# Prompt attention scores from split fp32r operands, with the keys stored earlier

## The chip, the cores and the metric

The kernel runs on the 8 cores of one Trainium2 chip. Every core runs the same program on its own 128 prompt tokens and one sample token; no core waits for another. The metric is the device time of the slowest core in microseconds: 360.07 us median of three runs (359.41 to 360.31).

## What is computed

One step of a decoder layer with two parallel head groups, a cross attention over 256 memory tokens and a gated MLP. The change is in the cross attention of the prompt tokens, and in the projection of its keys:

```python
def mem_kv(mem, g, w_kv):
    kv = rmsnorm(mem, g) @ w_kv
    k, v = jnp.split(kv, 2, axis=-1)
    ...

def cross_attend(h, mk, mv, w_q, w_o):
    B, L, _ = h.shape
    q = (h @ w_q).reshape(B, L, X_HEADS, X_HEAD_DIM)
    s = jnp.einsum('blhd,bmhd->bhlm', q, mk) * (X_HEAD_DIM ** -0.5)
    p = jax.nn.softmax(s, axis=-1)
    o = jnp.einsum('bhlm,bmhd->blhd', p, mv)
    return o.reshape(B, L, D_MODEL) @ w_o
```

There are 4 heads of 256 channels. The prompt's keys and values, computed here from the memory, are outputs too. The sample token attends over keys and values from a cache.

## The kernel before

Each core keeps activations with channels on the 128 partitions (blocks `[P, KB, tokens]`, KB = 8 blocks of 128 channels, NC = 129 tokens of its own, of which the last is the sample). All weights come as units of 512 KB, 128 units in all, in one fixed order: `f q i g u` (the mixer's input projection), `mk` (8 units, keys), `out` (8, output projection), `cq` (8, queries), `mv` (8, values), `co` (8, attention output), `ffn` (44), `down` (22). SP loads them into a ring of 10 buffers `raw`; a load (L325) waits until the unit that last used the buffer has been used (semaphore `used`, counted by TensorE). SP is one instruction stream in program order, so a wait ahead of one load holds the loads behind it, and all its transfers share one queue of the 16 DMA engines.

Two kinds of matmul are in use. A plain unit is multiplied in f32 (L1105), which the profile counts as two records per matmul. For the units of `f`, `i`, `mk` and `mv`, both operands are split into a high part, rounded to fp32r, and a low part, the rest; the product is the sum of three fp32r matmuls, high by high, high by low and low by high. ScalarE makes the high part of a unit (a copy, L469, into one of 6 buffers `w_hi`), VectorE the low part (a subtraction, L722, in place in the ring). Both do so in program order, at the places where `hi_upto` and `lo_upto` stand.

The stage around the change runs as follows. TensorE computes the keys unit by unit (`mem_keys`, L1265 to L1267, 24 matmuls with 256 columns each). VectorE scales each result into `kT` (`keys`, L905, eight times; semaphore `mk_evac`). Then TensorE does `out` and `cq`. VectorE makes the queries `qT` in two halves (L970, semaphore `cq_made`), each after ScalarE has made the scale `rb2` (L481, L482). TensorE does the first half of the values for the first 128 memory tokens (`mem_values(0, 0)`, L1345 to L1347), spreads the sample's query (L1358), does `mem_values(0, 1)`, then the prompt's scores (L1364: per head two f32 matmuls of `qT` with `kT`), then the transposes of the sample's score sums (L1369), `mem_values(1, 0)`, the transposes of the softmax (L1377), and `mem_values(1, 1)`.

VectorE, between these, works in this order: the sixth low part of the value weights, the product of the sample's query with the cached keys `kc` (L976) and its sum (L979, which L1369 waits for), the last two low parts, the maximum of the scores (L984), and, after ScalarE's exponentials (L645), the division (L989, which L1377 waits for).

SP's transfers in this stretch are the load of the cached keys `kc` (L368), weight loads, the load of the cached values `vc` (L370), weight loads, and the store of `kT` as the output `mem_k` (L373). ScalarE issues eight loads of down weights itself (`load_extra`, L633); the first three wait until the store of `kT` has landed (`stored`).

Of the kernel before, what the change touches and what calls it, by code (L numbers as in the profile page):

```python
# [20 lines left out]
ACT = mybir.ActivationFunctionType  # L21
F32 = mybir.dt.float32
F32R = mybir.dt.float32r
# [4 lines left out]
P = 128  # L28
D = 1024
KB = D // P  # L30
TP = 1024
NS = 8
OWN = TP // CORES
# [4 lines left out]
NC = OWN + 1  # L38
# [10 lines left out]
M = 256  # L49
XD = 256  # L50
# [46 lines left out]
def hybrid_core(nc, t):  # L97
    with ExitStack() as ctx:
# [4 lines left out]
        spot = [BASE]  # L103

        def put(name, shape, dt=F32, at=None):
            size = int(np.prod(shape[1:])) * 4
            off = spot[0] if at is None else at
            if at is None:
                spot[0] += (size + 31) // 32 * 32
            assert off + size <= TOP, (name, off + size - TOP)  # L110
            return nc.alloc_sbuf_tensor_at(name, list(shape), dt, offset=off)
# [31 lines left out]
        rb = put("rb", [P, PRE + XC])  # L143
        rt = put("rt", [P, PB + 2])
        ssq = put("ssq", [P, PB + 2])
        s_hi = put("s_hi", [P, FB, OWN], F32R, at=spot[0])
        zo = put("zo", [P, H, NC])
        fo = put("fo", [P, H, NC])
# [12 lines left out]
        b0 = spot[0]  # L161
# [6 lines left out]
        mem_hi = put("mem_hi", [P, KB, M], F32R, at=b0 + 8192)  # L168
        kpt = put("kpt", [P, PB, W], at=b0 + 16384)
        kT = put("kT", [P, KB, M], at=b0 + 16384)  # L170
        vnat = put("vnat", [P, 2, D], at=b0 + 24576)
        kc = put("kc", [P, 2, D], at=b0 + 32768)
        vc = put("vc", [P, 2, D], at=b0 + 40960)
# [29 lines left out]
        c2 = c1 + 14336  # L203
        vt = put("vt", [P, PB + 2, W], at=c2)
        xt = (put("xt0", [P, 3, D], at=c0), put("xt1", [P, 4, D], at=c2), put("xt2", [P, 2, D], at=c1))
        qT = put("qT", [P, KB, NC], at=c2)
        pr = put("pr", [P, H, XD], at=c2 + 4160)
        pT = put("pT", [P, KB, P], at=c2 + 8256)
        ps = put("ps", [P, M], at=c2 + 12352)
# [25 lines left out]
        stored = sem("stored")  # L235
# [38 lines left out]
        part_added, PARTS = vs_part, KB  # L274
        row_ss_made, ROW_SUMS = ssq_made, PB + 2
        extra_in = xt_in[0:2]
        block = ctx.enter_context(nc.Block())

        def pair_piece(n):
# [30 lines left out]
        def _(sp):  # L310
# [5 lines left out]
            def load_upto(u):  # L316

                while loaded[0] <= min(u, UNITS - 1):
                    n = loaded[0]
                    if DOWN <= n < DOWN + EXTRA:  # L320
                        loaded[0] += 1
                        continue
                    if n >= NSLOT:
                        sp.wait_ge(used, max(unit_at(ring(n) - NSLOT) + 1, 2))
                    sp.dma_start(*(pair_piece(3 + n) if n < 2 else unit(n, slice(0, KB)))).then_inc(raw_in[ring(n) % NSLOT], 16)  # L325
                    loaded[0] += 1
# [39 lines left out]
            sp.wait_ge(stored, 4 * 16)  # L366
            sp.wait_ge(ya_made, 1)
            sp.dma_start(kc[:, :, :], t["cache_k"]).then_inc(kc_in, 16)  # L368
            load_upto(FIRST["mv"] + 3)
            sp.dma_start(vc[:, :, :], t["cache_v"]).then_inc(vc_in, 16)  # L370
            load_upto(FIRST["mv"] + 7)
            sp.wait_ge(mk_evac, 8)
            sp.dma_start(t["mem_k"], kT[:, :, :]).then_inc(stored, 16)  # L373

            load_upto(FIRST["ffn"] + 3)
            sp.wait_ge(mv_evac, 4)
# [78 lines left out]
        def _(act):  # L455
            made = [0]

            def hi_upto(u):

                while made[0] < len(SPLIT) and SPLIT[made[0]] <= u:  # L460
                    m, n = made[0], SPLIT[made[0]]
                    act.wait_ge(*use_of(n))
                    if m >= 4:
                        act.wait_ge(used, m - 3 if m < 8 else max(SPLIT[m - NHIGH] + 1, 4))
                    if n < 2:
                        a, b = PIECES[3 + n]
                        act.activation(pair_hi[:, a:b, :, :], pair[:, a:b, :, :], ACT.Copy).then_inc(hi_made, 1)
                    else:
                        act.activation(w_hi[high(m)][:, :, :], raw[n % NSLOT][:, :, :], ACT.Copy).then_inc(hi_made, 1)  # L469
                    made[0] += 1  # L470
# [122 lines left out]
            for k in range(KB):  # L593
# [19 lines left out]
            step(act.activation(rn[:, :, :].rearrange("p (n h) c -> p n (h c)", n=2), pm[:, 0:2, 0:2 * NC], ACT.Ln, scale=1.0 / P,  # L613
                                bias=eps[:, 0:1]))
            act.activation(rn[:, :, :], rn[:, :, :], ACT.Exp, scale=-0.5).then_inc(rn_made, 1)
            hi_upto(FIRST["mv"] + 1)
            act.wait_ge(xss_done, 1)
            rms(rb2[:, :], bank[7][:, 0:NC], rbx_made, D)
# [14 lines left out]
                    act.dma_start(extra[n][:, :, :], t["weights"][DOWN + n].rearrange("p (k c) -> p k c", k=KB)).then_inc(extra_in[a > 0], 16)  # L633

            hi_upto(FIRST["mv"] + 5)
            act.wait_ge(stored, 5 * 16)
            load_extra(0, EARLY)
            hi_upto(FIRST["mv"] + 7)
# [68 lines left out]
        def _(dve):  # L707
# [260 lines left out]
            for n in range(2):  # L968
                dve.wait_ge(used, FIRST["cq"] + 4 * n + 4)
                dve.scalar_tensor_tensor(qT[:, 4 * n:4 * n + 4, :], pm[:, 4 * n:4 * n + 4, 0:NC], -SCALE,  # L970
                                         rb2[:, :].unsqueeze(1).to_broadcast([P, 4, NC]), ALU.mult, ALU.mult).then_inc(cq_made, 1)
                lo_upto(FIRST["mv"] + (3, 5)[n])

            dve.wait_ge(qb_done, 1)
            dve.wait_ge(kc_in, 32)
# [112 lines left out]
        def _(pe):  # L1088
# [270 lines left out]
            last.then_inc(qb_done, 1)  # L1359
            mem_values(0, 1)  # L1360

            for h in range(H):
                for d in range(2):
                    last = pe.matmul(pm[:, 4 + h // 2, h % 2 * XD:(h % 2 + 1) * XD], qT[:, 2 * h + d, 0:OWN], kT[:, 2 * h + d, :],  # L1364
                                     start=d == 0, stop=d == 1)
            last.then_inc(sc_done, 1)
            pe.wait_ge(ss_made, 1)
            for a in range(2):
# [185 lines left out]
```

## Time and profile before

| what | value |
|---|---|
| median of 3 runs | 360.07 us |
| lowest, highest | 359.41, 360.31 us |
| profiled execution, device time | 360.92 us |
| span of its slowest core (core 6) | 358.8 us |
| spans of all cores | 356.0 to 358.8 us |
| granted TensorE clock, core 6 | 0.992 of full speed |
| TensorE busy | 350.4 us, 98% of the span |
| VectorE, ScalarE, GpSimd busy | 200.5, 130.0, 31.2 us |
| chain that ended last | TensorE 92%, DMA 4%, VectorE 2%, ScalarE 1% |
| moved by DMA | 82.70 MB, mean 230 GB/s |

The span runs from the first to the last instruction of a core; the device time has some 2 us around it. A record is one instruction of the hardware profiler. Matmul ends are modelled, so the distance from one start to the next tells what a matmul costs, and a duration does not. Idle time of an engine other than TensorE costs nothing as long as TensorE does not wait for it.

### The profile page before, as it was taken

What the parts mean: (1) busy time and instruction counts of PE and PEld (TensorE: products, weight loads), DVE (VectorE), ACT (ScalarE), POOL (GpSimd) and SP (SyncE); (2) the same over time, 40 slices, a digit from 0 to 9 for tenths busy, and PEclk for the clock granted to TensorE, in tenths of its full rate; (3) what the DMA queues carried; (4) which work ended last, traced back from release to release, by engine and by line L of the source; (5) the groups of instructions that cost most, each with busy time, mean ns of one, the idle gap of its engine ahead of it and who ended that gap; (6) DMA issues with size and microseconds to landing.
All of it is one profiled execution on the core that took longest, in us unless ns stands there. A gap on an engine that the chain in (4) does not pass through costs nothing.

```text
span 358.8 us, 5886 instructions; the slowest of 8 cores (356.0 to 358.8 us)
## 1 busy us (share of the span) xinstructions
PE 350.4 (98%) x2452; PEld 326.8 (91%) x2452; DVE 200.5 (56%) x310; ACT 130.0 (36%) x217; POOL 31.2 (9%) x46
## 2 busy tenths in 40 slices
PE   5999999999999999999999999999999999999995
PEld 5999899888889999999999888999999999998884
DVE  1771179985002569822245755133466872498996
ACT  3656784074112287110014162101332331248233
POOL 1001031061000007200210000030000000000000
PEclk9899999999999999999999999999999999999998
DMA  6999982600004699976999999999999999991511
GB/s 136 318 329 329 308 296 75 226 0 2 0 0 153 219 306 200 180 225 210 315 301 337 310 295 337 290 315 295 314 342 332 335 302 321 300 299 73 158 77 59
DMA packets 24388, 82.70 MB, mean 230 GB/s; under 512 B 4249, under 2 KB 4761, under 8 KB 23339
## 3 DMA queue, kind: packets, MB, share of 16 engines
q1 hardware_dynamic: 23067, 78.01, 69.8%
q10 hardware_dynamic: 1296, 4.33, 4.3%
q8 instruction: 19, 0.31, 0.3%
q14 instruction: 6, 0.05, 0.0%
HBM read 79.11 MB, written 3.21 MB: 229 GB/s over the span
## 4 chain that ended last, share of the span: by engine, by line
PE 92%; DMA 4%; DVE 2%; ACT 1%; issue 0%; SPq 0%; DVEq 0%; ACTq 0%
PE pm L1105 40%; PE pm L1116 11%; PE pm L1208 4%; PE pm L1206 4%; PE pm L1207 4%; PE pm L1265 2%; PE pm L1266 2%; PE pm L1267 2%; PE pm L1345 2%; PE pm L1346 2%; PE pm L1347 2%; PE pm L1127 2%; DMA xp<-in_x_before 2%; DMA raw<-in_weights 2%; PE pm L1233 2%; PE pm L1426 2%
## 5 line engine op out<-in xcount | busy, mean ns | idle before, releaser
L1105 PE MATMUL pm<-xg,raw 128*128 128x129 f32 x832 | 93.6, 274 | 0.0
L1105 PEld LDWEIGHTS pm<-xg,raw 128*128 128x128 f32 x832 | 93.2, 191 | 0.0
L469 ACT ACTIVATE w_hi<-raw 128x1024 fp32r<-128x1024 f32 x22 | 22.3, 1051 | 47.5 <-DMA raw<-in_weights 31.9
L722 DVE TENSOR_TENSOR w_lo<-raw,w_hi 128x1024 fp32r<-128x1024 f32 x20 | 25.3, 1277 | 7.7 <-ACT w_hi L469 7.5
L1050 DVE TENSOR_TENSOR ab<-pm,rb 128x258 f32<-128x258 f32 x22 | 9.3, 427 | 30.0 <-PE pm L1105 24.8
L677 ACT ACTIVATE ab<-ab 128x129 f32<-128x129 f32 x22 | 6.8, 312 | 48.8 <-DVE ab L1050 48.8
L1105 PE MATMUL pm<-xog,raw 128*128 128x129 f32 (+1 forms) x192 | 23.2, 278 | 0.0
L1105 PEld LDWEIGHTS pm<-xog,raw 128*128 128x128 f32 x192 | 22.7, 191 | 0.0
L1206 PE MATMUL pm<-w_hi,xp_hi 128*128 128x512 f32 x56 | 21.9, 391 | 0.0
L1208 PE MATMUL pm<-w_lo,xp_hi 128*128 128x512 f32 x56 | 21.8, 390 | 0.0
L1207 PE MATMUL pm<-w_hi,xp_lo 128*128 128x512 f32 x56 | 21.8, 389 | 0.0
L1031 DVE SCALAR_TENSOR_TENSOR sacc<-raw,s,sacc 128x512 f32<-128x512 f32 x28 | 19.7, 746 | 0.1
L1265 PE MATMUL pm<-mem_hi,w_hi 128*128 128x256 f32 x64 | 18.7, 293 | 0.0
L1267 PE MATMUL pm<-mem_hi,w_lo 128*128 128x256 f32 x64 | 18.1, 283 | 0.0
L1266 PE MATMUL pm<-mem_lo,w_hi 128*128 128x256 f32 x64 | 18.1, 283 | 0.0
L957 DVE TENSOR_TENSOR xo<-pm,xo 128x129 f32<-128x129 f32 (+2 forms) x8 | 3.4, 427 | 22.9 <-PE pm L1105 22.9
L1116 PE MATMUL pm<-xp_hi,w_hi 128*128 128x448 f32 x64 | 16.0, 371 | 0.0
L551 ACT ACTIVATE vt<-pm,rt 128x512 f32<-128x512 f32 x8 | 5.5, 685 | 28.6 <-PE pm L1208 28.6
L447 POOL TENSOR_TENSOR xsq<-xo 128x129 f32<-128x129 f32 (+2 forms) x8 | 6.8, 850 | 90.3 <-DVE xo L957 90.3
L1105 PE MATMUL pm<-ao,raw 128*128 128x129 f32 x128 | 14.5, 275 | 0.0
L1105 PE MATMUL pm<-y,raw 128*128 128x129 f32 x128 | 14.5, 274 | 0.0
L1105 PEld LDWEIGHTS pm<-ao,raw 128*128 128x128 f32 x128 | 14.4, 191 | 0.0
(278 smaller groups left out, 681.8 us busy)
## 6 DMA issues: line engine op xcount, KB each, us to landing
raw<-in_weights SPq DMA_DIRECT2D x116, 512.0 KB, 8.6
extra<-in_weights ACTq DMA_DIRECT2D x8, 512.0 KB, 11.2
xp<-in_x_before SPq DMA_DIRECT2D x7, 448.0 KB, 9.5
xt<-in_x_rows SPq DMA_DIRECT2D x3, 1024.0 KB, 20.7
xt<-in_x_rows SPq DMA_DIRECT2D x2, 512.0 KB, 21.2
mem<-in_mem SPq DMA_DIRECT2D x1, 1024.0 KB, 6.4
kc<-in_cache_k SPq DMA_DIRECT2D x1, 1024.0 KB, 7.4
vc<-in_cache_v SPq DMA_DIRECT2D x1, 1024.0 KB, 9.9
```

What stands on the lines that cost most here:

```text
L469: act.activation(w_hi[high(m)][:, :, :], raw[n % NSLOT][:, :, :], ACT.Copy).then_inc(hi_made, 1)
L722: dve.tensor_tensor((w_hi[4 + n % 2] if n < 4 else w_lo[n % NSLOT])[:, :, :], raw[n % NSLOT][:, :, :], w_hi[high(m)][:, :, :].bitcast(F32) ...
L1031: dve.scalar_tensor_tensor(out, w, s[:, j, OWN:NC], out, ALU.mult, ALU.add).then_inc(part_added, 1)
L1050: dve.tensor_tensor(ab[f % 4][:, :, :], bank[f % 8].rearrange("p (a c) -> p a c", a=2)[:, :, 0:NC], rb3[:, :].unsqueeze(1).to_broadcast([P ...
L1105: last = pe.matmul(out, raw[u % NSLOT][:, k, :], x[:, k, cols], start=k == 0, stop=k == KB - 1)
L1116: last = pe.matmul(bank[F_BANK[h] + n][:, 0:HC], w, (xp_hi, xp_hi, xp_lo)[m][:, k, cols], start=k == 0 and m == 0, stop=k == KB - 1 and m ...
L1206: pe.matmul(out, xh, wh, start=k == 0, stop=False)
L1207: pe.matmul(out, xl, wh, start=False, stop=False)
L1208: last = pe.matmul(out, xh, wl, start=False, stop=k == KB - 1)
L1265: pe.matmul(out, whi(u, k), mem_hi[:, k, :], start=k == 0, stop=False)
L1266: pe.matmul(out, whi(u, k), mem_lo[:, k, :], start=False, stop=False)
L1267: last = pe.matmul(out, wlo(u, k), mem_hi[:, k, :], start=False, stop=k == KB - 1)
```

## The change

The prompt's scores are computed like the split units. New buffers `kT_hi`, `q_hi` lie over space that the mixer no longer needs; `kT_lo` and `q_lo` are written in place of `kT` and `qT`. ScalarE copies `kT` to `kT_hi` once all keys are made, ahead of the first splits of the value weights, and the two halves of the queries to `q_hi` behind the sixth. VectorE subtracts, behind its sixth low part. As `kT` is overwritten there, its store must have landed before: SP issues it right behind the load of the cached keys, and no longer behind the last value weight's load. TensorE waits for both low parts and runs three fp32r matmuls in place of each f32 one. Three semaphores that are at rest by then are used again with an offset.

```diff
--- before.py
+++ after.py
@@ -143,6 +143,8 @@
         rb = put("rb", [P, PRE + XC])
         rt = put("rt", [P, PB + 2])
         ssq = put("ssq", [P, PB + 2])
+        kT_hi = put("kT_hi", [P, KB, M], F32R, at=spot[0])
+        q_hi = put("q_hi", [P, KB, OWN], F32R, at=spot[0] + 8192)
         s_hi = put("s_hi", [P, FB, OWN], F32R, at=spot[0])
         zo = put("zo", [P, H, NC])
         fo = put("fo", [P, H, NC])
@@ -168,6 +170,7 @@
         mem_hi = put("mem_hi", [P, KB, M], F32R, at=b0 + 8192)
         kpt = put("kpt", [P, PB, W], at=b0 + 16384)
         kT = put("kT", [P, KB, M], at=b0 + 16384)
+        kT_lo = put("kT_lo", [P, KB, M], F32R, at=b0 + 16384)
         vnat = put("vnat", [P, 2, D], at=b0 + 24576)
         kc = put("kc", [P, 2, D], at=b0 + 32768)
         vc = put("vc", [P, 2, D], at=b0 + 40960)
@@ -204,6 +207,7 @@
         vt = put("vt", [P, PB + 2, W], at=c2)
         xt = (put("xt0", [P, 3, D], at=c0), put("xt1", [P, 4, D], at=c2), put("xt2", [P, 2, D], at=c1))
         qT = put("qT", [P, KB, NC], at=c2)
+        q_lo = put("q_lo", [P, KB, NC], F32R, at=c2)
         pr = put("pr", [P, H, XD], at=c2 + 4160)
         pT = put("pT", [P, KB, P], at=c2 + 8256)
         ps = put("ps", [P, M], at=c2 + 12352)
@@ -274,6 +278,9 @@
         part_added, PARTS = vs_part, KB
         row_ss_made, ROW_SUMS = ssq_made, PB + 2
         extra_in = xt_in[0:2]
+        keys_hi, KEYS_HI = exps_made, 4
+        query_hi, QUERY_HI = own_sig, 2
+        score_lo, SCORE_LO = b_made, 1
         block = ctx.enter_context(nc.Block())
 
         def pair_piece(n):
@@ -366,11 +373,11 @@
             sp.wait_ge(stored, 4 * 16)
             sp.wait_ge(ya_made, 1)
             sp.dma_start(kc[:, :, :], t["cache_k"]).then_inc(kc_in, 16)
+            sp.wait_ge(mk_evac, 8)
+            sp.dma_start(t["mem_k"], kT[:, :, :]).then_inc(stored, 16)
             load_upto(FIRST["mv"] + 3)
             sp.dma_start(vc[:, :, :], t["cache_v"]).then_inc(vc_in, 16)
             load_upto(FIRST["mv"] + 7)
-            sp.wait_ge(mk_evac, 8)
-            sp.dma_start(t["mem_k"], kT[:, :, :]).then_inc(stored, 16)
 
             load_upto(FIRST["ffn"] + 3)
             sp.wait_ge(mv_evac, 4)
@@ -613,6 +620,8 @@
             step(act.activation(rn[:, :, :].rearrange("p (n h) c -> p n (h c)", n=2), pm[:, 0:2, 0:2 * NC], ACT.Ln, scale=1.0 / P,
                                 bias=eps[:, 0:1]))
             act.activation(rn[:, :, :], rn[:, :, :], ACT.Exp, scale=-0.5).then_inc(rn_made, 1)
+            act.wait_ge(mk_evac, 8)
+            act.activation(kT_hi[:, :, :], kT[:, :, :], ACT.Copy).then_inc(keys_hi, 1)
             hi_upto(FIRST["mv"] + 1)
             act.wait_ge(xss_done, 1)
             rms(rb2[:, :], bank[7][:, 0:NC], rbx_made, D)
@@ -633,6 +642,9 @@
                     act.dma_start(extra[n][:, :, :], t["weights"][DOWN + n].rearrange("p (k c) -> p k c", k=KB)).then_inc(extra_in[a > 0], 16)
 
             hi_upto(FIRST["mv"] + 5)
+            for n in range(2):
+                act.wait_ge(cq_made, n + 1)
+                act.activation(q_hi[:, 4 * n:4 * n + 4, :], qT[:, 4 * n:4 * n + 4, 0:OWN], ACT.Copy).then_inc(query_hi, 1)
             act.wait_ge(stored, 5 * 16)
             load_extra(0, EARLY)
             hi_upto(FIRST["mv"] + 7)
@@ -970,6 +982,11 @@
                 dve.scalar_tensor_tensor(qT[:, 4 * n:4 * n + 4, :], pm[:, 4 * n:4 * n + 4, 0:NC], -SCALE,
                                          rb2[:, :].unsqueeze(1).to_broadcast([P, 4, NC]), ALU.mult, ALU.mult).then_inc(cq_made, 1)
                 lo_upto(FIRST["mv"] + (3, 5)[n])
+            dve.wait_ge(stored, 5 * 16)
+            dve.wait_ge(keys_hi, KEYS_HI + 1)
+            dve.tensor_tensor(kT_lo[:, :, :], kT[:, :, :], kT_hi[:, :, :].bitcast(F32), ALU.subtract).then_inc(score_lo, 1)
+            dve.wait_ge(query_hi, QUERY_HI + 2)
+            dve.tensor_tensor(q_lo[:, :, 0:OWN], qT[:, :, 0:OWN], q_hi[:, :, :].bitcast(F32), ALU.subtract).then_inc(score_lo, 1)
 
             dve.wait_ge(qb_done, 1)
             dve.wait_ge(kc_in, 32)
@@ -1359,10 +1376,13 @@
             last.then_inc(qb_done, 1)
             mem_values(0, 1)
 
+            pe.wait_ge(score_lo, SCORE_LO + 2)
             for h in range(H):
-                for d in range(2):
-                    last = pe.matmul(pm[:, 4 + h // 2, h % 2 * XD:(h % 2 + 1) * XD], qT[:, 2 * h + d, 0:OWN], kT[:, 2 * h + d, :],
-                                     start=d == 0, stop=d == 1)
+                out = pm[:, 4 + h // 2, h % 2 * XD:(h % 2 + 1) * XD]
+                for k in (2 * h, 2 * h + 1):
+                    pe.matmul(out, q_hi[:, k, :], kT_hi[:, k, :], start=k % 2 == 0, stop=False)
+                    pe.matmul(out, q_lo[:, k, 0:OWN], kT_hi[:, k, :], start=False, stop=False)
+                    last = pe.matmul(out, q_hi[:, k, :], kT_lo[:, k, :], start=False, stop=k % 2 == 1)
             last.then_inc(sc_done, 1)
             pe.wait_ge(ss_made, 1)
             for a in range(2):
```

SP's queue around the load of the cached keys `kc` (L368 of before, L375 of the change); `raw` are the ring's buffers, and `raw_56` here takes the second unit of `cq`. Before:

```order
L325 DMA raw_55<-in_weights 128x1024
L368 DMA kc<-in_cache_k 128x2048
L325 DMA raw_56<-in_weights 128x1024
L325 DMA raw_57<-in_weights 128x1024
L325 DMA raw_58<-in_weights 128x1024
```

With the change:

```order
L332 DMA raw_55<-in_weights 128x1024
L375 DMA kc<-in_cache_k 128x2048
L377 DMA out_mem_k<-kT 128x2048
L332 DMA raw_56<-in_weights 128x1024
L332 DMA raw_57<-in_weights 128x1024
```

The store `out_mem_k` is new at this place; before, it stood 15 weight loads and the load of `vc` further down:

```order
L370 DMA vc<-in_cache_v 128x2048
L325 DMA raw_57<-in_weights 128x1024
L325 DMA raw_58<-in_weights 128x1024
L325 DMA raw_49<-in_weights 128x1024
L325 DMA raw_50<-in_weights 128x1024
L373 DMA out_mem_k<-kT 128x2048
L325 DMA raw_51<-in_weights 128x1024
```

So 15 loads of weights and the cached values are now queued behind the store instead of ahead of it.

VectorE from the second half of the queries to the maximum of the scores. Before:

```order
L970 SCALAR_TENSOR_TENSOR qT<-pm,rb_102 128x516
L722 TENSOR_TENSOR w_lo_67<-raw_57,w_hi_73 128x1024
L722 TENSOR_TENSOR w_lo_68<-raw_58,w_hi_74 128x1024
L976 TENSOR_TENSOR kc<-kc,pm 128x2048
L979 TENSOR_REDUCE ss_col<-kc 128x8
L722 TENSOR_TENSOR w_lo_59<-raw_49,w_hi_69 128x1024
L722 TENSOR_TENSOR w_lo_60<-raw_50,w_hi_70 128x1024
L984 TENSOR_REDUCE nmax<-pm 128x4
```

With the change:

```order
L982 SCALAR_TENSOR_TENSOR qT<-pm,rb_104 128x516
L734 TENSOR_TENSOR w_lo_67<-raw_57,w_hi_73 128x1024
L734 TENSOR_TENSOR w_lo_68<-raw_58,w_hi_74 128x1024
L987 TENSOR_TENSOR kT_lo<-kT,kT_hi 128x2048
L989 TENSOR_TENSOR q_lo<-qT,q_hi 128x8x128
L993 TENSOR_TENSOR kc<-kc,pm 128x2048
L996 TENSOR_REDUCE ss_col<-kc 128x8
L734 TENSOR_TENSOR w_lo_59<-raw_49,w_hi_69 128x1024
L734 TENSOR_TENSOR w_lo_60<-raw_50,w_hi_70 128x1024
L1001 TENSOR_REDUCE nmax<-pm 128x4
```

The two subtractions L987 and L989 are put ahead of the product with the cached keys, and everything down to the maximum stands behind them.

## Rows read from the trace of the kernel before

All rows are of core 6, the slowest.

**Rows 1.** Page, part 1: busy us and share of the span of each engine.

```profile
PE 350.4 (98%) x2452; PEld 326.8 (91%) x2452; DVE 200.5 (56%) x310; ACT 130.0 (36%) x217; POOL 31.2 (9%) x46
```

**Rows 2.** Stretches: length, busy us by engine, granted clock, DMA share, GB/s.

```profile
164.00:196.00 32.00, 32.00 (x284) 31.91 (x284) 12.37 (x18) 4.70 (x6) 3.43 (x4) 1.00 0.93 296
...
228.00:270.00 42.00, 42.00 (x378) 42.00 (x377) 17.03 (x36) 8.50 (x20) 3.37 (x4) 1.00 1.00 312
```

**Rows 3.** Timeline of TensorE, 188 to 217: start, us, engine, line, out<-in, count.

```profile
188.24 7.31 PE L1105 MATMUL pm<-xg,raw 128*128 128x129 f32 x64
...
207.18 3.61 PE L1364 MATMUL pm<-kT,qT 128*128 128x256 f32 x16
...
210.63 0.38 PE L1369 MATMUL pm<-ident,ss_col 128*4 128x128 f32 x2
...
216.33 1.03 PE L1377 MATMUL pm<-ident,pr 128*128 128x128 f32 x8
```

**Rows 4.** Timeline of TensorE: start of a unit of keys, and what follows.

```profile
157.00 0.36 PE L1265 MATMUL pm<-mem_hi,w_hi 128*128 128x256 f32 x1
...
159.95 1.04 PE L1312 MATMUL pm<-osq,ones 128*128 128x258 f32 x4
```

**Rows 5.** Timeline of ScalarE, 189 to 208; in brackets idle before, and releaser.

```profile
189.16 0.31 ACT L482 ACTIVATE rb<-rb 128x129 f32<-128x129 f32 x1
...
196.33 1.06 ACT L469 ACTIVATE w_hi<-raw 128x1024 fp32r<-128x1024 f32 x1 [4.33 <-DMA raw<-in_weights]
197.70 1.07 ACT L469 ACTIVATE w_hi<-raw 128x1024 fp32r<-128x1024 f32 x1 [0.31 <-DMA raw<-in_weights]
203.35 1.39 ACTq L633 DMA_DIRECT2D extra<-in_weights  x3
207.43 1.06 ACT L469 ACTIVATE w_hi<-raw 128x1024 fp32r<-128x1024 f32 x1 [8.67 <-PE pm L1347]
```

**Rows 6.** Timeline of VectorE, 166 to 216.

```profile
166.77 0.42 DVE L905 TENSOR_TENSOR kT<-pm,rbm 128x256 f32<-128x256 f32 x1 [2.08 <-PE pm L1267]
...
198.79 1.23 DVE L722 TENSOR_TENSOR w_lo<-raw,w_hi 128x1024 fp32r<-128x1024 f32 x1
201.91 2.29 DVE L976 TENSOR_TENSOR kc<-kc,pm 128x2048 f32<-128x2048 f32 x1 [1.89 <-PE pm L1358]
204.23 2.29 DVE L979 TENSOR_REDUCE ss_col<-kc 128x8 f32<-128x2048 f32 x1
208.52 2.36 DVE L722 TENSOR_TENSOR w_lo<-raw,w_hi 128x1024 fp32r<-128x1024 f32 x2 [2.01 <-ACT w_hi L469]
210.83 1.23 DVE L984 TENSOR_REDUCE nmax<-pm 128x4 f32<-128x1024 f32 x1
...
214.27 1.22 DVE L989 TENSOR_TENSOR pr<-pr,rden 128x1024 f32<-128x1024 f32 x1
```

**Rows 7.** Timeline of SP's DMA queue: issue, us of issuing, line, what, count.

```profile
164.44 0.33 SPq L368 DMA_DIRECT2D kc<-in_cache_k  x1
166.77 18.19 SPq L325 DMA_DIRECT2D raw<-in_weights  x11
...
186.42 5.91 SPq L325 DMA_DIRECT2D raw<-in_weights  x4
192.38 0.44 SPq L373 DMA_DIRECT2D out_mem_k<-kT  x1
```

**Rows 8.** DMA issues in 190 to 191: count, KB each, us to landing (median).

```profile
raw<-in_weights SPq DMA_DIRECT2D x1, 512.0 KB, 8.8
```

**Rows 9.** DMA issues in 193 to 194.

```profile
raw<-in_weights SPq DMA_DIRECT2D x1, 512.0 KB, 11.3
```

**Rows 10.** DMA issues in 166 to 184.

```profile
raw<-in_weights SPq DMA_DIRECT2D x10, 512.0 KB, 6.7
```

**Rows 11.** DMA issues in 160 to 161.

```profile
raw<-in_weights SPq DMA_DIRECT2D x1, 512.0 KB, 3.3
```

**Rows 12.** DMA issues in 249 to 250.

```profile
raw<-in_weights SPq DMA_DIRECT2D x1, 512.0 KB, 11.5
```

**Rows 13.** DMA issues in 311 to 314.

```profile
raw<-in_weights SPq DMA_DIRECT2D x2, 512.0 KB, 5.5
```

## Prediction

> **What bounds the kernel now.** The first view is the page's list of engines: TensorE is busy 350.4 us of the span [rows 1]. The table by stretches says that this is no average: in 164 to 196 and again in 228 to 270 us TensorE is busy in every microsecond, at the full granted clock (the last but two columns), while the DMA engines are 93 to 100% busy at 296 and 312 GB/s [rows 2]. Nobody waits for DMA there, but nothing is spare either. So two things count: how long TensorE works, and whether a wait is put ahead of it. The reader should then look at the stage itself on TensorE [rows 3]: the scores (L1364, eight f32 matmuls that the profile counts as 16 records) start at 207.18, the transposes of the sample's scores (L1369) at 210.63, and the transposes of the softmax (L1377) at 216.33, with no idle entry ahead of any. On VectorE [rows 6] the softmax that L1377 needs is finished at 214.27 + 1.22 = 215.49, that is 0.84 us before TensorE comes for it. That is the smallest slack of the stage and the place where this change is decided.
>
> **The change, part by part.**
>
> *The score matmuls.* Removed are 16 records, which take 210.63 - 207.18 = 3.45 us [rows 3]. Added are 24 fp32r matmuls, 128x128 by 256 columns. The keys' own projection runs exactly that form, 24 to a unit: from 157.00 to 159.95, 2.95 us [rows 4]. TensorE gains 3.45 - 2.95 = 0.50 us, all of it on the path, as TensorE is full behind it.
>
> *High parts on ScalarE.* One copy of 128x2048 and two of 128x512. A split of 128x1024 takes 1.06 us [rows 5], so the first costs about 2.1 us and the other two about 1.1 us together. The first waits for the last evacuation of the keys (L905, 166.77 + 0.42 = 167.2 [rows 6]) and is done near 169.3. ScalarE does no work there before its splits of the value weights, the last four of which stand in rows 5 or come after them, so the first copy costs nothing; without that cover it would cost its 2.1 us. The other two stand behind the split at 197.70, which ends at 198.76. ScalarE's next split is at 207.43, released by TensorE [rows 5], so 1.1 us fit there; what matters is when they begin, below.
>
> *Low parts on VectorE.* A subtraction of 128x2048 and one of 128x1024, put between the sixth low part of the value weights (it ends at 198.79 + 1.23 = 200.02) and the product of the cached keys [rows 6]. For the first I take 2.29 us, what L976 takes for 2048 elements, for the second the 1.23 us of L722. VectorE idles only from 200.02 to 201.91, so 3.52 us do not fit: the low parts end at 203.54, the product at 205.85, its sum (L979) at 208.17 instead of 206.52. Behind them stand the last two low parts, which need ScalarE's split at 207.43 and so started at 208.52; they and then the maximum (L984) can now start at 208.17 + 2.36 = 210.53, against 210.83 before. So the VectorE row absorbs the new work with only **0.30 us** left over. The scores themselves need q_lo at 207.18, 3.6 us later than 203.54; the sample's transposes need L979 by 207.18 + 2.95 = 210.13, 2.0 us later than 208.17. TensorE, 0.50 us earlier, comes for the softmax at 215.83, when 215.49 is past. Were that all, the time would fall by 0.50 us.
>
> *The stored keys, moved ahead of 15 weight loads.* This is the expensive part. SP used to issue the store of 1 MB at 192.38; now it waits for the keys' last evacuation at 167.2 and issues it behind the load of the cached keys (164.44), ahead of the load that it used to issue at 166.77 [rows 7]. SP's own wait and issue delay that one load by some 0.9 us; it is the weight of the second query unit, due about 15 us later, so this is free. Not free are the bytes: all 15 weight loads up to the eighth of the value weights, and the cached values, which are queued behind the store in the same queue and were ahead of it before. VectorE's new subtraction waits for this store to land; a store issued at 167.2 has over 30 us for it.
>
> The price of the store for what is queued behind it stands in the trace: the load issued in 190 to 191 us, ahead of the store, landed 8.8 us later [rows 8], the one issued in 193 to 194, behind it, 11.3 us [rows 9]. That is **2.5 us**. The question is what is left of it when the fifth and sixth value weights land, some 30 us on. Lower bound 0: the queue makes it good. Upper bound 3.4 us: 1 MB at the 312 GB/s of rows 2. Between 166 and 184 us ten loads land in 6.7 us (median) [rows 10], where a lone one takes 3.3 us [rows 11]: a backlog of some 3 us stands in the queue all that time, so that there is no idle DMA time that the store could fill. Later in the FFN a backlog does shrink, from 11.5 us in 249 to 250 [rows 12] to a median of 5.5 us in 311 to 314 [rows 13], 6 us in 62, or 0.1 us per us; over 20 us that would be 2 us, but the loads of rows 10 start from half that backlog and do not get shorter. I take 2.5 us, nearest to rows 8 and 9.
>
> The HBM Reference of the Trainium skill (Specifications) gives each of two cores that stream at once about 358 GB/s. By it core 6 would have 62 GB/s spare at the 296 GB/s of rows 2, in 20 us 1.2 MB, more than the store: the 2.5 us would be 0, and the sum would end at -0.5 instead of +1.4 us. The trace speaks against that, with 312 GB/s at a DMA share of 1.00.
>
> *What 2.5 us do.* Few of the loads have readers in a hurry. The high part of the second value weight and the scale rb2 behind it on ScalarE (L482, done at 189.47 [rows 5]) move to 192.0; the last query unit on TensorE, which waits for it, starts after three quarters of the 7.31 us of rows 3, at 193.7. Free, with 1.7 us left. But the fifth and sixth value weights are what ScalarE waits for at 196.33 and 197.70 (both entries name the DMA [rows 5]). The sixth low part then ends at 202.5, and the row above moves with it: low parts of the scores 206.0 (TensorE wants them at 207.18: still free), L979 at 210.7 (TensorE stands 0.5 us from 210.13, covered by what follows), the maximum at 210.53 + 2.5 = 213.0, 2.2 us later than before. From the maximum's start to the end of L989 it is 215.49 - 210.83 = 4.66 us, so the softmax is ready at 217.7. L1377 started at 216.33. **Sum: +1.4 us**, as an equation: backlog - 0.30 - 0.84. Everything behind L1377 is TensorE without idle time and moves along. ScalarE's three loads for the down projection (203.35 [rows 5]) waited for the store; now they follow the query's high parts, 200 + 2.5, so that they move little. The DMA queue has moved the same bytes by 204 us in both.
>
> The sum belongs to the profiled execution: 360.92 us, span 358.8; it would become 362.3. That execution lies 0.85 us above the median of 360.07, from which I count: **361.4 us**.
>
> **The rivals.**
>
> *The backlog is made good (not slower).* If the queue recovers by the 0.1 us per us of rows 12 and 13, or has the rate that the page above gives, 0 to 1 us is left at the sixth value weight. The point that decides is 0.30 + 0.84 = 1.14 us: below it TensorE keeps part of its 0.50 us, and the time is 359.6 to 360.1. For it: rows 13 end at 5.5 us, below the 6.7 of rows 10, so a queue under such loads can be shorter. Against it: all eight cores make their stores at about the same time, and rows 10 show no recovery after the cached keys' load.
>
> *The stall costs clock.* TensorE would stand still for 0.5 us ahead of L1369 and 1.4 us ahead of L1377, which it does nowhere in the middle of the kernel now. If the granted clock fell to 1.2 GHz behind that, each microsecond so spent would give half of it away; the 5.7 us from L1369 to L1377 bound the stretch that I would expect to be hit, so up to 2.8 us more, 364.2 at worst, about 363 likely. The rows show no such stall and so neither the one nor the other.
>
> *The scores do not get cheaper.* If the 24 matmuls pay for the switching of their operands and take the 3.45 us as before, the softmax still ends the wait, so the forecast stays at 361.4; only the first rival would lose its gain and end at 360.1. The opposite, a gain over 1.1 us, would take matmuls at under half the price of rows 4.
>
> **How the numbers follow.** About 0.3%, 1.08 us, can be told from no change here; by the equation that is a backlog of 2.2 us. Forecast (1.14 to 3.4 us left): 0.64, of which 0.48 lie above 2.2 us and 0.16 below. Backlog made good: 0.27, within 0.3%, with 0.01 beyond it as faster. Stall and clock: 0.06, slower. Anything that gains over 1.08 us: 0.03. Faster 0.04, same 0.42, slower 0.54. The range takes in the first rival's 359.6 nearly whole and the upper bound of the backlog, 360.07 + 3.4 - 1.14 = 362.3, with 0.5 us on top as another core may have the later loads: 359.7 to 362.8. The forecast's own range is 360.1 to 362.8.
>
> **What would show it.** In the changed profile: 24 score matmuls in about 2.95 us; the store's issue at about 167 us; loads behind it at 9 us where rows 10 have 6.7; ScalarE's splits at 196.33 and 197.70 about 2.5 us later; TensorE idle ahead of the softmax's transposes with VectorE as releaser; the maximum following the last low part without a gap. The prediction is wrong if the fifth and sixth value weights are split at the same time as before (then a gain of 0.5 us), or if TensorE waits at the scores themselves.

## The result, and the profile after the change

The change made the kernel slower: 362.97 us median against 359.61 us in runs beside it, a ratio of 1.0078 with a 95% interval of 1.0057 to 1.0099, or +2.0 to +3.6 us on the 360.07 of before. By that ratio the time is 362.9 us, just above the forecast range's upper end of 362.8. The profiled execution took 363.95 us; its slowest core is core 4 with a span of 361.9 us, and the others end at 355.4 to 360.4 us. Ratios compare executions in which every core was granted 0.99 or more of TensorE's clock; on the chip of e6 to e9 two to six cores stood at 0.92 in each profile, as did cores 4 and 5 in that of e3, so that e6 to e9 give no ratio and of all five only the other cores are read.

The page's list of engines, core 4 (busy us, share of the span, instructions):

```profile
PE 350.7 (97%) x2460; PEld 326.3 (90%) x2460; DVE 203.4 (56%) x312; ACT 133.4 (37%) x220; POOL 31.1 (9%) x46
```

Busy time says little here: it stands where it stood [rows 1], and the span is 3 us longer (361.9 against 358.8). What is new is idle time in one stage. Timeline of TensorE on core 4, at the four places of the stage (start, us, engine, line, operation; in brackets idle before, and what ended it):

```profile
195.55 2.05 PE L1122 MATMUL pm<-xg,raw 128*128 128x129 f32 x16 [0.72 <-ACT rb L489]
...
209.27 0.28 PE L1383 MATMUL pm<-kT_hi,q_hi 128*128 128x256 f32 x1
209.39 0.28 PE L1384 MATMUL pm<-kT_hi,q_lo 128*128 128x256 f32 x1
...
211.98 0.28 PE L1385 MATMUL pm<-kT_lo,q_hi 128*128 128x256 f32 x1
212.63 0.38 PE L1389 MATMUL pm<-ident,ss_col 128*4 128x128 f32 x2 [0.38 <-DVE ss_col L996]
...
219.47 1.09 PE L1397 MATMUL pm<-ident,pr 128*128 128x128 f32 x8 [0.96 <-DVE pr L1006]
```

The scores are cheaper, 0.12 us from start to start and 2.83 us for all 24, where [rows 3] have 3.45. But TensorE now stands still three times: the last query unit waits for rb2, the sample's transposes for their sum, and the softmax's transposes (L1397, before L1377) for the division. The chain of work that ended last, on core 4, tells what the last two wait for (start, us, what):

```profile
189.28 13.10 DMA raw<-in_weights
...
202.40 1.07 ACT w_hi L476
...
204.64 2.29 DVE kT_lo L987
206.92 1.13 DVE q_lo L989
208.06 2.21 DVE kc L993
...
210.29 2.29 DVE ss_col L996
212.58 2.27 DVE w_lo L734 x2
214.84 1.14 DVE nmax L1001
...
218.19 1.23 DVE pr L1006
...
219.47 1.09 PE pm L1397 x8
```

One weight load, the sixth of the value weights, lands 13.10 us after its issue; from there ScalarE and VectorE work without a gap to TensorE's stop. ScalarE's timeline on core 4 answers to [rows 5]:

```profile
168.30 1.91 ACT L624 ACTIVATE kT_hi<-kT 128x2048 fp32r<-128x2048 f32 x1 [4.85 <-DVE kT L917]
191.24 1.06 ACT L476 ACTIVATE w_hi<-raw 128x1024 fp32r<-128x1024 f32 x1 [21.03 <-DMA raw<-in_weights]
193.84 1.06 ACT L476 ACTIVATE w_hi<-raw 128x1024 fp32r<-128x1024 f32 x1 [1.54 <-DMA raw<-in_weights]
194.80 0.35 ACT L488 ACTIVATE rb<-pm,eps 128x129 f32<-128x129 f32 x1
...
201.05 1.06 ACT L476 ACTIVATE w_hi<-raw 128x1024 fp32r<-128x1024 f32 x1 [3.52 <-DMA raw<-in_weights]
202.40 1.06 ACT L476 ACTIVATE w_hi<-raw 128x1024 fp32r<-128x1024 f32 x1 [0.29 <-DMA raw<-in_weights]
```

The new copy L624 is free, but rb2 (L488) and every split now come late behind a DMA. SP's queue on core 4 (issue, us of issuing, line, what) shows the store at its new place [rows 7], and the DMA issues of 166 to 184 us what it does to the loads behind it [rows 10]:

```profile
165.50 0.33 SPq L375 DMA_DIRECT2D kc<-in_cache_k  x1
168.29 0.34 SPq L377 DMA_DIRECT2D out_mem_k<-kT  x1
168.70 17.34 SPq L332 DMA_DIRECT2D raw<-in_weights  x11
```

```profile
raw<-in_weights SPq DMA_DIRECT2D x10, 512.0 KB, 11.1
out_mem_k<-kT SPq DMA_DIRECT2D x1, 1024.0 KB, 8.0
```

That is core 4. The same view of core 6, the core of all rows of before:

```profile
raw<-in_weights SPq DMA_DIRECT2D x11, 512.0 KB, 8.7
```

The cores are not alike. To compare them I count from the first `out` matmul of each core, which comes 0.65 us ahead of the store's issue: S is the start of ScalarE's split of the sixth value weight, T the start of the softmax's transposes (L1377, L1397), both from the timelines of all cores.

| core | 0 | 1 | 2 | 3 | 4 | 5 | 6 | 7 |
|---|---|---|---|---|---|---|---|---|
| S before | 30.63 | 31.03 | 30.35 | 30.82 | 31.65 | 30.48 | 31.13 | 30.20 |
| S after | 34.18 | 34.92 | 34.88 | 32.23 | 34.76 | 33.46 | 32.52 | 34.32 |
| T before | 49.75 | 49.76 | 49.75 | 49.75 | 49.75 | 49.76 | 49.76 | 49.75 |
| T after | 51.25 | 51.99 | 51.95 | 49.38 | 51.83 | 50.54 | 49.60 | 51.40 |

After the change T - S is 17.07 or 17.08 on seven cores (17.15 on core 3), so **the sixth value weight sets the end on these seven**, and on core 3 nearly so. It came 1.4 to 4.5 us later than before, 3.1 us in the mean. In each pair of cores (0 and 1, 2 and 3, 4 and 5, 6 and 7) the one that reached `out` later, here 1, 2, 4 and 7, is served worse: 3.9 us in the mean against 2.3 us. Core 6 gains 0.16 us by the change; cores 1, 2 and 4 lose 2.1 to 2.2 us, and the metric is the slowest core. Core 4's span adds up: it reached `out` 1.07 us later than core 6 did before (167.64 against 166.57), the stage took 2.15 us longer, and 358.8 + 1.07 + 2.15 = 362.0, where 361.9 was measured.

### The profile page after: what moved, and what is told of

Same layout as the page of the kernel before. It is cut to its first block, busy times and chain, and to the rows that moved or that the text cites. A ratio compares the mean times of both kernels' runs of the same rounds, so it can differ in the third digit from the quotient of the medians.

```text
span 361.9 us, 5908 instructions; the slowest of 8 cores (355.4 to 361.9 us)
## 1 busy us (share of the span) xinstructions
PE 350.7 (97%) x2460; PEld 326.3 (90%) x2460; DVE 203.4 (56%) x312; ACT 133.4 (37%) x220; POOL 31.1 (9%) x46
## 4 chain that ended last, share of the span: by engine, by line
PE 72%; DMA 9%; DVE 9%; ACT 4%; issue 3%; SPq 1%; DVEq 0%; ACTq 0%
PE pm L1122 36%; PE pm L1133 10%; DMA raw<-in_weights 7%; PE pm L1225 4%; PE pm L1224 4%; PE pm L1223 4%; DVE sacc L1048 3%; DMA xp<-in_x_before 2%; PE pm L1282 2%; PE pm L1283 2%; PE pm L1284 2%; PE pm L1144 2%; PE pm L1410 1%; PE pm L1238 1%; ACT w_hi L681 1%
## 5 line engine op out<-in xcount | busy, mean ns | idle before, releaser
L734 DVE TENSOR_TENSOR w_lo<-raw,w_hi 128x1024 fp32r<-128x1024 f32 x20 | 24.9, 1264 | 11.9 <-ACT w_hi L476 11.6
```

Of the source, the lines that this page charges most:

```text
L734: dve.tensor_tensor((w_hi[4 + n % 2] if n < 4 else w_lo[n % NSLOT])[:, :, :], raw[n % NSLOT][:, :, :], w_hi[high(m)][:, :, :].bitcast(F32) ...
```

## The experiments

The first theory is that two things together cost the time: the loads behind the early store are late, and VectorE's row behind them is longer by the two low parts. The second theory takes VectorE's row as the cause alone, the third the late loads. All ratios are against the kernel before, run beside each.

**One part alone.** `e1_store_only` is the kernel before with the store moved and nothing else:

```diff
             sp.dma_start(kc[:, :, :], t["cache_k"]).then_inc(kc_in, 16)
+            sp.wait_ge(mk_evac, 8)
+            sp.dma_start(t["mem_k"], kT[:, :, :]).then_inc(stored, 16)
...
-            sp.wait_ge(mk_evac, 8)
-            sp.dma_start(t["mem_k"], kT[:, :, :]).then_inc(stored, 16)
```

> The kernel before with the store of the keys issued at its new, early place and nothing else changed (f32 scores, no split). Theory 1 (the store's bytes delay the value weights, and VectorE's longer row turns the delay into a stall; both are needed): loads behind the store land 2.5 to 5 us later as in the changed kernel, but VectorE's row has its 1.9 us of idle time and another 2 us ahead of the last two low parts, so only the wait of the last query unit for rb2 is left: 0 to +0.8 us against before. Theory 2 (VectorE's 3.5 us of new work are the cost, the store is harmless): 0 us, and loads as before. Theory 3 (the late loads stall TensorE by themselves): +2 to +2.8 us.

Measured: 1.0015 (0.9994 to 1.0037). The sixth split came 2.8 to 6.5 us later than in the kernel before, 4.6 us in the mean, but T was not moved by it; all that was lost, 0.6 to 2.3 us on six cores, was TensorE's wait for rb2. Waits of core 0 (us in total, times, longest):

```profile
PE pm L1105 <- ACT rb L482: 2.0, 1, 2.0
```

So late loads alone cost 0.5 us by the ratio (-0.2 to +1.3), which excludes the third theory, and not at the place that the prediction feared. They are not free: in the profiled execution cores 0 and 6 lost 2.3 us to them, as much as the worst core of the change, with loads that were later than there.

`e2_store_late` is the change with the store at its old place; `kT_lo` has a buffer of its own instead:

```diff
-        kT_lo = put("kT_lo", [P, KB, M], F32R, at=b0 + 16384)
+        kT_lo = put("kT_lo", [P, KB, M], F32R, at=xohl_at)
...
-            sp.wait_ge(mk_evac, 8)
-            sp.dma_start(t["mem_k"], kT[:, :, :]).then_inc(stored, 16)
...
-            dve.wait_ge(stored, 5 * 16)
```

> The changed kernel with kT_lo in a buffer of its own (over space that the values' projection no longer needs), so that the store can go back to its old place; VectorE's new work stays where the change put it. Theory 1: loads land as before, VectorE's row just fits (0.30 us left), TensorE gains its 0.50 us: -0.5 us against before, no idle entry at the scores or the softmax. Theory 2: +1.5 to +2.8 us, as in the changed kernel. Theory 3: -0.5 us.

Measured: 0.9998 (0.9981 to 1.0015). That excludes the second theory, but the 0.5 us that the first one expected is not seen either, though the interval still allows it. The scores take 2.83 us, yet in the profiled execution the gain is lost again on cores 2, 3, 4 and 7, and most of it on core 6. On core 2 the sixth split happened to come at S = 34.09, and T is 51.15, 17.06 later: the longer row behind a load that was late without an early store. Two of core 2's waits:

```profile
PE pm L1397 <- DVE pr L1006: 1.0, 1, 1.0
PE pm L1389 <- DVE ss_col L996: 0.7, 1, 0.7
```

On core 7 it is another thing, seen in ScalarE's timeline:

```profile
196.32 1.13 ACT L648 ACTIVATE q_hi<-qT 128x512 fp32r<-128x512 f32 x2
203.40 3.76 ACTq L643 DMA_DIRECT2D extra<-in_weights  x3
207.26 1.06 ACT L477 ACTIVATE w_hi<-raw 128x1024 fp32r<-128x1024 f32 x1 [9.81 <-issue]
```

ScalarE's three loads, which wait for the store, took 3.76 us to issue (1.39 in [rows 5]) and held the seventh split behind them; TensorE then waited 1.4 us for the softmax.

**The row shortened.** `e3_lo_early` leaves the store early, and VectorE makes `kT_lo` right after the last keys, in a buffer of its own; `e4_both` has that and the late store:

```diff
             keys(7)
+            dve.wait_ge(keys_hi, KEYS_HI + 1)
+            dve.tensor_tensor(kT_lo[:, :, :], kT[:, :, :], kT_hi[:, :, :].bitcast(F32), ALU.subtract).then_inc(score_lo, 1)
```

> The changed kernel, store early as there, but kT_lo made in a buffer of its own right behind the last evacuation of the keys, where VectorE idles for 6.7 us; only q_lo stays in the tight row. Theory 1: the loads are as late as in the changed kernel, but the row is 2.3 us shorter: with 4 us of delay on the later core of a pair 4 - 0.3 - 2.3 - 0.84 = +0.6 us there, plus the wait for rb2 of 0.5 to 0.7 us: +0.2 to +1.3 us against before. Theory 2: -0.5 us. Theory 3: +2 to +2.8 us.

> Both: store at its old place, kT_lo made early in a buffer of its own. All three theories: -0.5 us against before (the price of the scores alone, 2.95 against 3.45 us), as neither the loads nor VectorE's row are late. A gain below 0.2 us would say that the fp32r scores do not save what a unit of keys costs less.

Measured: 1.001 (0.9987 to 1.0033) and 0.9982 (0.9963 to 1.0001). In e3, T - S is 14.86 us on the waiting cores 0, 2 and 6, 2.21 less than with the change, which is the subtraction taken out (2.29 us). e4 keeps all of the cheaper scores on five cores, T = 49.11; on cores 1, 2 and 4, where the three loads were slow to issue, T is 0.7 to 0.9 us later. Loads alone (without the cheaper scores) +0.15%, row alone (with them) -0.02%, both +0.78%: the parts don't add up, as each uses the slack that the other one needs. Of the three theories the first holds.

**Is it the bytes ahead, or a store among loads?** `e8_swap` and `e11_swap` (the same kernel on two chips) put the early store where the load of the cached keys was, that load where the one of the cached values was, and the values' load behind the eighth value weight; as many bytes as in the kernel before then stand ahead of each value weight. `e9_swap_lo_early` and `e10_swap_lo_early` have the early `kT_lo` of e3 as well.

```diff
-            sp.dma_start(kc[:, :, :], t["cache_k"]).then_inc(kc_in, 16)
             sp.wait_ge(mk_evac, 8)
             sp.dma_start(t["mem_k"], kT[:, :, :]).then_inc(stored, 16)
             load_upto(FIRST["mv"] + 3)
-            sp.dma_start(vc[:, :, :], t["cache_v"]).then_inc(vc_in, 16)
+            sp.dma_start(kc[:, :, :], t["cache_k"]).then_inc(kc_in, 16)
             load_upto(FIRST["mv"] + 7)
+            sp.dma_start(vc[:, :, :], t["cache_v"]).then_inc(vc_in, 16)
```

> The change, but the early store of the keys takes the place of the cached keys' load, that load the old place of the cached values' load, and that one the place behind the eighth value weight. As many bytes as before the change are then queued ahead of each value weight; the low parts stay where the change has them. If the bytes queued ahead are what counts, the raw loads issued in 168 to 184 us land in some 6 to 7 us as before the change (9 to 12 with it), the last query unit does not wait for rb2, and the time is within 0.2% of the kernel before, 0.6 to 0.9% below the change. If a store that is on its way among the loads is itself what disturbs (reads and writes of memory mixed, all eight cores at once), the loads stay at 9 us and more and the time stays 0.5 to 0.8% above the kernel before.

> The same swap of the transfers, and the keys' low part in a buffer of its own, made by VectorE before the value weights. Both costs are gone by the first theory: every core keeps the whole 0.6 us of the cheaper scores, L1389 to L1397 as before at 5.7 us, the time 0.1 to 0.2% below the kernel before. If the early store disturbs by itself, it stays above the kernel before by what the store alone cost, 0.1 to 0.2%.

> The swap of the transfers with the keys' low part early, on another chip. First theory (bytes queued ahead, and VectorE's longer row): no core waits in the stage, scores 2.83 us, L1389 to L1397 5.7 us, out to co 60.3 us on all eight, time 0.1 to 0.2% below the kernel before. If a store among the loads disturbs by itself: 0 to 0.2% above it.

> The swap of the transfers alone, low parts where the change has them, on another chip. First theory: loads issued in 166 to 184 us land in 6.5 to 9 us on all cores, rb2 in time, VectorE's row alone takes some of the gain on the cores with the later loads: within 0.2% of the kernel before. If a store among the loads disturbs by itself: 0.5 to 0.8% above.

Core 6 of e8 and both cores of e9 that are read have no wait in the stage, core 7 of e8 waits 1.0 us for the softmax. On the other chip e11 measured 1.0006 (0.9986 to 1.0026): the median load of 168 to 184 us lands in 7.9 to 9.6 us (5.8 to 7.3 before, 8.6 to 11.6 with the change), and cores 1, 3, 5 and 6 wait for the softmax with T - S at 17.06 to 17.08. Fewer bytes ahead took most of the loss away, but only about half of the lateness: S is 1.6 us later in the mean of the cores than in the one profile of before, where the change has 3.1. The store is issued some 2.8 us later than the load whose place it takes; whether that is the rest, or the store among the loads, was not taken apart.

**e10 measured 0.9982 (0.9966 to 0.9999)**, 359.01 us against 359.86: T is 49.11 on all eight cores, 0.64 us less than before, and nothing else of the stage moved. All of TensorE's waits on core 5:

```profile
PE pm L1150 <- POOL zero L409: 1.8, 1, 1.8
PE pm L1133 <- ACT xp_hi L513: 0.9, 2, 0.5
PE pm L1474 <- DVE sq_sum L1097: 0.7, 1, 0.7
```

None of the three lies in this stage. Its VectorE timeline shows why: `kT_lo` is made in a gap 33 us earlier, and the last row is short again.

```profile
166.68 2.29 DVE L966 TENSOR_TENSOR kT_lo<-kT,kT_hi 128x2048 fp32r<-128x2048 f32 x1 [1.98 <-ACT kT_hi L625]
...
199.76 1.22 DVE L989 TENSOR_TENSOR q_lo<-qT,q_hi 128x1024 fp32r<-128x1024 f32 x1
```

Here S was 33.45 at most; with the row of 14.86 us that e3 measured, S may be 49.11 - 14.86 = 34.25 before TensorE waits.

**The dose.** `e12_dose` is the change with a second megabyte behind the store, the cached values loaded once more than needed:

```diff
             sp.dma_start(t["mem_k"], kT[:, :, :]).then_inc(stored, 16)
+            sp.dma_start(vc[:, :, :], t["cache_v"]).then_inc(vc_in, 16)
             load_upto(FIRST["mv"] + 3)
+            sp.wait_ge(vc_in, 32)
             sp.dma_start(vc[:, :, :], t["cache_v"]).then_inc(vc_in, 16)
...
```

The wait keeps the two loads into one buffer apart and held nothing: on core 4 the first, issued at 166.07, landed 12.6 us later, and SP came to the second at 183.45.

> The change with a second transfer of 1 MB behind the early store: the cached values are loaded there once more (and again at their old place). First theory: the loads behind it land 2.5 us (the better served core of a pair) to 5 us (the other) later again, and as every slack is used up by now the time rises by as much, the slowest core's 3 to 5 us above the change, 1.5 to 2.2% above the kernel before. If the backlog is made good within 30 us, under 1 us on top of the change.

Measured: 1.0139 (1.0109 to 1.0168), 0.6% above the change, or 2.2 us; expected were 3 to 5, a miss in size. S rose to 35.64 to 37.99; by the place in the pair, the means are 37.66 for the later cores (34.72 with the change) and 35.98 for the others (33.10), 2.9 us more on both. So a further megabyte, here of loads alone, costs about 3 us at the sixth value weight, and what a later core has on top of its partner it does not get twice. Core 4 of this run, its load issues of 168 to 184 us and its two waits in the stage:

```profile
raw<-in_weights SPq DMA_DIRECT2D x9, 512.0 KB, 14.5
```

```profile
PE pm L1124 <- ACT rb L491: 2.8, 1, 2.8
...
PE pm L1399 <- DVE pr L1008: 1.0, 1, 1.0
```

**Do the waits add up?** `e6_rb2_first` and `e13_rb2_first` (the same kernel) are the change with rb2 on ScalarE and the first half of the queries on VectorE ahead of the first two splits, so that the last query unit no longer waits for late loads:

```diff
             act.wait_ge(mk_evac, 8)
             act.activation(kT_hi[:, :, :], kT[:, :, :], ACT.Copy).then_inc(keys_hi, 1)
-            hi_upto(FIRST["mv"] + 1)
...
-            lo_upto(FIRST["mv"] + 1)
```

> The change with the scale rb2 (ScalarE) and the first half of the queries (VectorE) ahead of the first two splits of the value weights instead of behind them. If the wait of the last query unit for rb2 is a part of the loss by itself, the 0.6 to 0.7 us on the losing cores go and the time falls by 0.1 to 0.2% against the change. If the waits further down (sample's sums, softmax) only grow by what this one gives back, as the late fifth and sixth value weights are what sets them, the time stays within 0.1% of the change, and the idle time ahead of the transposes grows by as much.

> The change with the scale rb2 and the first half of the queries ahead of the first two splits of the value weights, on another chip. In the change's profile L1397 starts 17.07 us behind ScalarE's split of the sixth value weight on every core that waits. If that chain alone sets the end, TensorE's wait for rb2 goes, the waits ahead of L1389 and L1397 take it over, L1397 still starts 17.07 us behind the sixth split, and the time stays at 0.6 to 0.9% above the kernel before. If the waits add up instead, the 0.1 to 1.0 us of rb2 come off: 0.4 to 0.6% above.

Measured by e13: 1.0075 (1.0046 to 1.0104), as the change itself. The wait for rb2 is gone on all cores (in e6 on the four that are read, too), and the waits behind it took its time, on four cores up to the scores themselves. Core 2 of e13:

```profile
PE pm L1380 <- DVE q_lo L986: 2.0, 1, 2.0
...
PE pm L1386 <- DVE ss_col L993: 1.4, 1, 1.4
...
PE pm L1394 <- DVE pr L1003: 1.0, 1, 1.0
```

Its S is 37.08 and T 54.15, again 17.07 apart. A wait ahead of another that ends later is worth nothing here.

**Issuing later.** `e7_issue_last` is e4 with ScalarE's three loads behind its last split:

```diff
+            hi_upto(FIRST["mv"] + 7)
             act.wait_ge(stored, 5 * 16)
             load_extra(0, EARLY)
-            hi_upto(FIRST["mv"] + 7)
```

> Store at its old place, keys' low part early in a buffer of its own, and ScalarE's three loads of down weights issued behind its last split of the value weights instead of ahead of it. If the slow issue of these loads (up to 4.0 us where 1.4 were usual) is what kept three cores from the full gain, all eight cores show 2.83 us of scores, 5.7 us from the sample's transposes to the softmax's, and no later wait; the time is 0.15 to 0.2% below the kernel before. If the later landing of those loads costs at the down projection instead, it shows there and the gain is 0 to 0.1%.

A miss. Only cores 0, 3 and 4 of the six that are read have the whole gain. On the others eight issues now stand in a row ahead of the exponentials, and TensorE waits for the softmax as in e2. Core 1:

```profile
207.43 1.73 ACTq L643 DMA_DIRECT2D extra<-in_weights  x1
...
209.19 2.51 ACTq L643 DMA_DIRECT2D extra<-in_weights  x4
211.74 0.69 ACT L638 ACTIVATE vnat<-pm,rmt 128x512 f32<-128x512 f32 x1 [3.26 <-issue]
```

## Why the prediction was right, and which terms were not

The direction, the mechanism (late loads, then VectorE's row, then TensorE at the softmax) and the equation "backlog less slack" were right; the size was about half of what came, +1.4 us where the ratio says +2.0 to +3.6, so that the time came out just beyond the range's upper end.

*The score matmuls.* Forecast -0.50 us, measured 3.45 - 2.83 = 0.62. The unit of keys that gave the price [rows 4] was 0.12 us too dear.

*The high parts* cost nothing, as forecast: 1.91 us at 168.30, the others 1.14 us together.

*VectorE's row.* Both subtractions took what was taken for them, 2.29 and 1.22 us. The slack, forecast as 0.30 + 0.84 = 1.14 us, is 49.76 - 17.07 - 31.13 = 1.56 us on core 6: on VectorE an instruction starts up to 0.1 us ahead of the recorded end of the one before it (204.64 + 2.29 = 206.93, and q_lo starts at 206.84), and the sum of durations counted that overlap at most steps. Over the cores this slack is 1.0 to 2.5 us, as S before differs. The wait of the sample's transposes (L1389), forecast at 0.5 us, is 0.4 to 1.4 us on the five cores that have it.

*The backlog* is the term that failed. Forecast were 2.5 us [rows 8, 9], with bounds of 0 and 3.4; measured are 3.1 us in the mean of the cores, 1.4 on core 6 for which the sum was made, 3.9 on the later cores of the pairs and 4.5 at most. Put into the equation with the measured slack, core 6 gives 1.39 - 1.56 = -0.17 (T moved by -0.16), core 2 gives 4.53 - (49.75 - 17.07 - 30.35) = +2.20. So on the core for which the sum was made it had the wrong sign, and the time rose by the other cores: that the forecast still pointed the right way was in part luck. The step that was wrong is to make the sum for one core and allow others 0.5 us: the time is that of the slowest of eight, and the spread of this term over the cores is as large as the term. Where the rest lies between these 2.2 us and the 2.8 of the ratio is open, as only one execution was profiled.

*"Free, with 1.7 us left"* was wrong of rb2. Its limit was 2.5 + 1.7 = 4.2 us; the second value weight's split, ahead of it on ScalarE, came 4.0 to 5.3 us later on the later cores of the pairs (25.28 to 26.20 from `out`, where before had 20.28 to 21.29), and TensorE waited on all four of them, 0.1 to 1.0 us. In the change this wait costs nothing by itself, as e13 shows; in e1 it is the whole cost.

*The rival that the backlog is made good* is partly true. Between the second split and the sixth, 9 us, the lateness of the later cores shrinks from 4.9 to 3.9 us in the mean, some 0.1 us per us, the rate that was read from [rows 12, 13]. It starts too high to get below the deciding point, the measured slack of each core, except on cores 3 and 6: 1.4 us late with 1.9 and 1.6 us of slack.

The HBM Reference of the Trainium skill (Specifications) says that the two cores of a pair share one memory's bandwidth, about 358 GB/s each when both stream. By the estimate made from that figure the backlog would have been gone; the trace disagrees: all eight cores were late, with a DMA share of 0.93 to 1.00 at 295 to 323 GB/s in 164 to 196 us. Whether the sharing is why the cores of a pair were served unequally is not shown; no run here let one of them stream alone.

*The clock* did not fall: the stretch from `co` to `down` takes 93.10 or 93.11 us on every core before and after, and the granted clock is 0.992 to 0.998. *The scores that do not get cheaper* did not happen either.

## What to carry to other kernels

Follow a late load to the last engine that is idle for it and measure that distance once (here 17.07 us from the sixth split to the softmax's transposes); the time moves by what the load is late beyond it, and waits that end before it neither add nor, when removed, give anything back. A transfer moved forward in a full queue delays what stands behind it, here by some 3 us per megabyte at the sixth value weight, and on several cores the price must be taken from the worst-served one, not from the profiled one. Work that must be added is cheapest in a gap before the late data comes: moving one subtraction of 2.29 us there, and giving the store another transfer's place, turned +0.78% into -0.18%.

## What the hardware showed beyond that

In all four pairs of the profiles with the change, with e11 and with e12, and also with e1, e10 and e13, the core that reached `out` later got its loads later still; its loads of 168 to 184 us took 11.1 to 11.6 us in the change (core 0, a partner, 10.7; the other three 8.6 to 9.4). Issuing three loads from ScalarE took between 1.3 and 4.0 us, with the long times only where the store stood at its late place and had landed just before (the kernel before, e2, e4). Why, no run here settles for either. A matmul of 128x128 by 256 columns in fp32r went through every 0.118 us, 24 in 2.83 us, with the operands changing at each.
